# Ten places instead of eight for the cache tiles of the samples' sparse attention, two of them in the layer's input

### Which function is being tuned?

```python
o_cmp, p_cmp = gqa_attend(q, kcmp, vcmp, cmp_end[None, :] <= qpos[:, None])
idx = select_blocks(sel_importance(p_cmp.sum(axis=2), n_sel), qpos, n_sel)
o_slc = selected_attend(q, qpos, kb, vb, idx)          # kb, vb: past and new rows in blocks of 64
o_win = gqa_attend(q, kw_ext, vw_ext, window_mask(qpos, kpos))[0]
o_nsa = gate[..., 0:1] * o_cmp + gate[..., 1:2] * o_slc + gate[..., 2:3] * o_win
mixed = jnp.concatenate([a_out, o_nsa.reshape(b, t, NSA_WIDTH)], axis=-1) @ w_out
# per layer: x = x + rmsnorm(mixer(rmsnorm(x))), then cross-attention to 256 memory tokens, then SwiGLU
```

### What was edited?

The list of places gets two more, 8 and 9, which lie in `x`; GpSimd writes them once the first norm has read x. x is loaded again by SyncE after the samples' attention, behind the prompt's memory, and the first residual waits for it. The order of the places changes too. The three copies of kept rows go from GpSimd, ahead of the first window tile, to SyncE, behind the fifth scores of the prompt's attention. ScalarE waits for the last values of the window instead of a values tile before it writes `whi` again.

```diff
--- before.py
+++ after.py
@@ -195,7 +195,7 @@
 
 XC = 2
 XW = 4
-SLC_PLACES = [0, 1, 2, 3, 6, 7, 4, 5]
+SLC_PLACES = [0, 1, 2, 3, 7, 8, 9, 6, 4, 5]
 MEM_PLACES = [0, 1, 2, 3, 4, 5, 6, 7, 8, 9, 0, 1, 2, 3, 6, 7]
 PLACE = []
 TURN = []
@@ -210,7 +210,7 @@
         if kind == "cmp":
             s = n % NC
         else:
-            s = MEM_PLACES[n - TILE[kind, 0, "k", 0]] if kind.startswith("mem") else SLC_PLACES[(n - n0) % 8]
+            s = MEM_PLACES[n - TILE[kind, 0, "k", 0]] if kind.startswith("mem") else SLC_PLACES[(n - n0) % 10]
         PLACE.append(s)
         turns[s] = turns.get(s, 0) + 1
         TURN.append(turns[s])
@@ -480,6 +480,9 @@
                 return whi_f[:, :, :].rearrange("p a n -> p (a n)")
             if s == NC + XC + 1 and TILES[n][0] in ("win", "slc"):
                 return sums4[:, 0:2048]
+            if s >= NC + XC + 2 and TILES[n][0] in ("win", "slc"):
+                at = (s - NC - XC - 2) * 2048
+                return x[:, :, :].rearrange("p c t -> p (c t)")[:, at:at + 2048]
             if s >= NC + XC:
                 return swork[:, (s - NC - XC) * 2048:(s - NC - XC) * 2048 + 2048]
             if s >= NC and TILES[n][0].startswith("mem"):
@@ -517,11 +520,18 @@
                     if (name, i) in (("w_out0", 3), ("w_out1", 0)):
 
                         if name == "w_out0":
+                            sp.wait_ge(S("pa_sc"), 5)
+                            sp.dma_start(o["wink_s"], a["winold_k"]).then_inc(S("win_copied"), 16)
+                            sp.dma_start(o["winv_s"], a["winold_v"]).then_inc(S("win_copied"), 16)
+                            sp.dma_start(o["poolold"], a["poolold"]).then_inc(S("win_copied"), 16)
                             sp.wait_ge(S("so_done"), 2)
                         else:
                             sp.wait_ge(S("xf_ready"), 8)
                             sp.wait_ge(S("pool_set"), 5)
                         sp.dma_start(memn, a["mem"]).then_inc(S("mem_loaded"), 16)
+                        if name == "w_out0":
+                            sp.dma_start(x[:, :, 0:TP], a["xp"]).then_inc(S("x_back"), 16)
+                            sp.dma_start(x[:, :, TP:T], a["xs"]).then_inc(S("x_back"), 16)
                     if i == 3 and name == "w_in1a":
 
                         acc_done(sp, ACC["down0"] + 7)
@@ -574,6 +584,8 @@
                     pool.wait_ge(S("pa_pv"), 32)
                 elif s == NC + XC + 1:
                     pool.wait_ge(S("sub_ready"), 32)
+                elif s >= NC + XC + 2:
+                    pool.wait_ge(S("h_ready"), 8)
                 if s >= NC + XC and kind not in ("win", "slc"):
                     acc_done(pool, acc_of(f"xq{kind[3]}", 7))
                 dst = place_of(n)
@@ -629,9 +641,6 @@
                     at += 1
             for n in range(at, TILE["win", 0, "k", 0]):
                 tile(n)
-            pool.dma_start(o["wink_s"], a["winold_k"]).then_inc(S("win_copied"), 16)
-            pool.dma_start(o["winv_s"], a["winold_v"]).then_inc(S("win_copied"), 16)
-            pool.dma_start(o["poolold"], a["poolold"]).then_inc(S("win_copied"), 16)
             for n in range(TILE["win", 0, "k", 0], TILE["mem0", 0, "k", 0]):
                 tile(n)
             for l in range(2):
@@ -933,7 +942,7 @@
                 act.activation(spn[0:TS, :], ps[0:TS, 3, 0:P], ACT.Copy).then_inc(S("spn_trc"), 1)
                 if not hb:
                     soft_first(1)
-            act.wait_ge(S("sv_used"), 9)
+            act.wait_ge(S("sw_pv"), 2)
             for m in range(2):
                 w_hi(WSEG["w_out0"][0] + m)
             act.wait_ge(S("so_done"), 2)
@@ -1177,6 +1186,8 @@
             def residual_between(name, r, between):
 
                 inverse(name)
+                if r == 0:
+                    dve.wait_ge(S("x_back"), 32)
                 dve.wait_ge(S("y_ready"), Y_DONE[r])
                 for c in range(8):
                     w_next(between, c)
```

### Where does the old version spend its time?

How to read it: one execution, slowest core, us unless ns; L and a number is a source line. 1 busy time by engine, 2 the same in 40 slices (tenths; PEclk the granted TensorE clock), 3 DMA queues, 4 the chain that set the end, 5 groups by cost and what they waited for, 6 DMA issues and landing times.

```text
span 1886.2 us, 32191 instructions
## 1 busy us (share of the span) xinstructions
PE 1784.0 (95%) x13639; PEld 1631.4 (86%) x13639; DVE 933.4 (49%) x1392; ACT 689.7 (37%) x1158; POOL 209.9 (11%) x198
## 2 busy tenths in 40 slices
PE   5998987899999999999999998899999999999996
PEld 4786555698977999999999998898969999999996
DVE  5894974447442644444312766646433644444223
ACT  2113754555234432222222428545244422222221
POOL 2451003221210000000000010113001000000000
PEclk9998999999999999999999999999999999999998
DMA  7897018745461122222222222536432222222221
GB/s 260 337 391 282 1 68 325 289 169 177 169 257 46 56 90 89 89 89 83 87 85 92 62 81 72 186 110 236 164 128 90 65 82 87 89 89 87 83 92 67
DMA packets 59656, 254.75 MB, mean 135 GB/s; under 512 B 10224, under 2 KB 10624, under 8 KB 45904
## 3 DMA queue, kind: packets, MB, share of 16 engines
q1 hardware_dynamic: 40320, 135.39, 21.9%
q0 software_dynamic: 14656, 109.53, 14.5%
q10 hardware_dynamic: 4576, 8.34, 1.2%
HBM read 244.89 MB, written 12.68 MB: 137 GB/s over the span
## 4 chain that ended last, share of the span: by engine, by line
PE 83%; DVE 9%; ACT 3%; DMA 3%; issue 1%; POOL 1%; SPq 0%; DVEq 0%; ACTq 0%; POOLq 0%
PE ps L1684 80%; PE ps L2018 2%; DMA mc<-in_cmpv,idx 1%; DVE small L1341 1%; DVE wring_r L1215 1%; ACT whi_r L723 1%; DVE work L1351 1%; DVE work L1170 1%; ACT work L923 1%; DMA big<-in_slck,idx 1%; DVE x L1175 1%; DVE mc L1645 1%; PE ps L1931 0%; DMA big<-in_mem 0%; DMA cst<-in_const 0%
## 5 line engine op out<-in xcount | busy, mean ns | idle before, releaser
L1684 PE MATMUL ps<-work_r,whi_r 128*128 128x272 f32 x4352 | 754.9, 290 | 17.7 <-DVE wring_r L1215 7.7
L1684 PEld LDWEIGHTS ps<-work_r,whi_r 128*128 128x128 f32 x4352 | 628.3, 189 | 28.8 <-issue 11.6
L723 ACT ACTIVATE whi_r<-wring 128x1024 fp32r<-128x1024 f32 (+1 forms) x232 | 242.4, 1045 | 783.6 <-PE ps L1684 782.4
L1684 PE MATMUL ps<-work_r,wring_r 128*128 128x272 f32 x2432 | 508.6, 290 | 0.0
L1215 DVE TENSOR_TENSOR wring_r<-wring,whi_r 128x1024 fp32r<-128x1024 f32 (+1 forms) x232 | 281.2, 1212 | 417.0 <-ACT whi_r L723 416.8
L1684 PEld LDWEIGHTS ps<-work_r,wring_r 128*128 128x128 f32 x2432 | 383.4, 190 | 0.0
L1684 PE MATMUL ps<-mc_r,whi_r 128*128 128x272 f32 x1216 | 246.4, 288 | 0.0
L598 POOL TENSOR_TENSOR sums<-sums 128x544 f32<-128x544 f32 (+1 forms) x60 | 83.9, 1399 | 1084.3 <-ACT sums L677 1082.8
L1684 PE MATMUL ps<-big_r,whi_r 128*128 128x272 f32 (+1 forms) x960 | 193.9, 287 | 0.0
L1684 PEld LDWEIGHTS ps<-mc_r,whi_r 128*128 128x128 f32 x1216 | 189.1, 188 | 0.2
L1684 PEld LDWEIGHTS ps<-big_r,whi_r 128*128 128x128 f32 x960 | 151.4, 189 | 0.6 <-DVE wring_r L1215 0.4
(11 more groups left out here) (314 smaller groups left out, 1983.6 us busy)
## 6 DMA issues: line engine op xcount, KB each, us to landing
wring<-w_ffn SPq DMA_DIRECT2D x88, 512.0 KB, 3.7
wring<-w_down SPq DMA_DIRECT2D x32, 512.0 KB, 3.6
mc<-in_memk POOLq DMA_DIRECT2D x12, 1024.0 KB, 9.3
wring<-w_w_out SPq DMA_DIRECT2D x16, 512.0 KB, 3.8
wring<-w_mk SPq DMA_DIRECT2D x16, 512.0 KB, 3.6
wring<-w_mv SPq DMA_DIRECT2D x16, 512.0 KB, 3.7
wring<-w_xq SPq DMA_DIRECT2D x16, 512.0 KB, 3.7
wring<-w_xo SPq DMA_DIRECT2D x16, 512.0 KB, 3.7
```

Source lines behind the costliest of these rows:

```text
L723: act.activation(dst, src, ACT.Copy).then_inc(S("w_hi"), 1)
L1684: return pe.matmul(out, lhsT, rhs, start=start, stop=stop, **kw)
```

### How fast was the old version?

| | before |
|---|---|
| median of 3 runs | 1891.04 us (1890.7 to 1891.56) |
| span of the profiled execution | 1886.2 us |
| TensorE busy | 1784.0 us (95%) |
| VectorE, ScalarE, GpSimd busy | 933.4, 689.7, 209.9 us |
| moved by the GpSimd queue q0 | 109.53 MB |
| share of TensorE, of DMA in the chain that ended last | 83%, 3% |

### What was expected?

The prediction took TensorE in the samples' attention to be bound by waits for cache tiles lacking a free place. It summed 1891.0 - 5.9 (earlier keys landing), copies nothing and reload even, to 1885.1 us, range 1882.5 to 1888.5.

### Did it help?

Faster: a run takes 0.6% less time than it did.

The changed kernel took 1881.42 us, the median of four runs (1878.98 to 1885.25), against 1891.3 us of the kernel before beside them (four runs, 1890.7 to 1892.65). Two later timings of the same kernel gave less gain: 1885.73 us against 1892.08 (0.9962, 0.9949 to 0.9975) and 1884.21 against 1891.94 (0.9963, 0.9947 to 0.9979).

A forecast was written before the change was run, and what follows sets the result against it.

The forecast's parts named there:

- The landing: Second half of the samples' attention: the fourth keys tile goes out at 317.20, lands at 324.6 instead of 330.47, 5.9 us earlier.
- the length of the waits: TensorE's waits for tiles in the samples' attention, 7.8 us together, were the most that more places could give back.
- The copies: Copies of kept rows only leave a busy stretch of the queues for a quiet one; nobody waits for them, given nothing.
- The reload of the layer's input: Behind the prompt's memory load in the same queue, it should run after it; taken as even.
- a rival: The reload shares the transfer with the prompt's memory, doubling its 9.41 us: 9.4 us lost, about 1894.5 us; chance of slower 0.05.

The follow-up runs named there:

- the second and the third execution: Profiled executions of the changed kernel timed again without edit: medians 1885.73 us against 1892.08 and 1884.21 us against 1891.94 of the kernel before.

### Why the direction was right and the size too small

**The main cause.** Two more places let the loads of the second half's keys go out sooner, and the stage of the samples' attention became 7.0 us shorter. The first timing showed a gain of 9.9 us, the forecast was 5.9; the stage accounts for 1.1 of the 4.0 us between them, and the rest is scatter (below). Four executions with ten places take 52.2 to 52.4 us from the first issue behind the used values to the load of the prompt's memory; two with eight places and no other edit in the stage take 59.1 and 59.4 us. Ten places without the moved copies gave the same ratio as the whole change (0.9963 beside 0.9962), and the moved copies alone gave 0.9999. The 7.0 us consist of 5.26 us from an earlier landing and 1.76 us from TensorE's clock behind it.

**The landing: right, 0.6 us too much.** The prediction said that the load which ends the wait would go out in the second slot behind the used values instead of the fourth, and land 5.9 us sooner. It does go out there. It took 7.9 to 8.0 us in four executions where the prediction took 7.4 from a load in the same slot before. From the first issue behind the values to the first turn on the last tile it is 9.3 us (317.89 to 327.19) instead of 14.56 (315.96 to 330.52): 5.3 us.

**What failed: the wait was priced by its length alone.** The prediction said that what follows in that half is TensorE's own work, which was right, but it took that work to have the same length as before: a change of its length stood in the sum at nothing, without a reason, and the length of the waits, 7.8 us, was called the most to be gained. That missing term measured 1.8 us. Before, TensorE was busy 1.12 us of the last 4 us of the wait, and behind the wait its granted clock was 0.53 for 4 us, near the lower of its two levels (1.2 of 2.4 GHz); the 20 transposes there took 4.22 us. With ten places the clock is 1.00 in the 4 us behind the wait and the same 20 take 2.40 us. This repeats: 1.00 in all four executions with ten places, 0.53 and 0.54 in the two with eight and no other edit in the stage. The kernel before, ahead of the end of the wait and behind it, then the changed kernel behind it (stretch, length, TensorE busy, granted clock, DMA share, GB/s):

```profile
326.52:330.52 4.00, 1.12 (x5) 0.62 1.01 426
330.52:334.52 4.00, 4.00 (x20) 0.53 1.01 426
```

```profile
327.19:331.19 4.00, 4.00 (x34) 1.00 1.00 418
```

From the last turn to the last values the stretch shrank from 36.24 to 34.48 us. The kernel before with extra transposes in these waits, its loads untouched, had a clock of 1.00 behind them and 34.43 us for this stretch. So it is the idle time ahead, not the places, that sets the clock there. That kernel as a whole was not faster (1893.7 against 1892.08 us, ratio 1.0008, 0.9997 to 1.002); in its one trace it was 0.5 us, 0.7 us and 1.2 us longer elsewhere, for reasons not shown. So the 1.8 us are shown for the stretch, and not by any time of a whole kernel.

The Trainium skill, "TensorE: Matmul & The Clock Gate", Part 1, says that the slow clock is the idle state and that activity lifts it. The trace agrees: 0.53 behind the sparse stretch, 1.00 when that was filled.

**What is left: scatter, and a range too narrow for it.** The 7.0 us of the stage would have given about 1884 us, and the median of all 16 runs of the changed kernel lies there (1884.4 us, 7.4 us below the kernel before). Times of whole kernels cannot tell 7.0 us from the forecast 5.9: the intervals of the two later timings run from 4.7 to 9.6 us and from 4.0 to 10.0 us of gain. It is the traces that tell them apart. The first four had a median of 1881.42, since two of them were 1878.98 and 1879.24; none of the other twelve ran below 1881.05. Single runs of one kernel lie up to 9 us apart, in the changed one (1878.98 to 1887.48) and in the kernel before (1887.42 to 1896.41). The prediction had three runs of the kernel before, 1890.7 to 1891.56 us, and gave scatter no term. That the measured median fell below the range is thus mostly the draw of the first four runs. Why those two were lowest is open. No trace of them is kept. The mean granted clock of each run is: it was 0.990 in the run of 1878.98 us, the highest of the 16, but 0.986 in the one of 1879.24 us, within the range of the other fourteen (0.983 to 0.988). Part of the scatter can be seen. Rows of the chain in two executions of the changed kernel, in layer 1 (start, us, what):

```profile
1179.90 12.28 PE ps L1695 x96
...
1200.40 49.09 PE ps L1695 x364
```

```profile
1179.09 12.28 PE ps L1695 x96
...
1200.86 45.79 PE ps L1695 x360
```

From the start of the first row to the end of the second it is 69.59 us in the one and 67.56 us in the other, for the same work; the mean granted clock of the stretch is 0.95 and 0.97. So 2 us of the difference between these two executions (1885.25 and 1882.33 us) lie in this stretch, and its clock is lower in the slower one. It is not the only place: a third execution was no faster than the first (1885.77 us) though the stretch took 67.50 us in it, at a clock of 1.00.

**The copies: right.** The later copies of kept rows were given nothing, and with them alone moved the kernel took 1892.18 us against 1892.08 (ratio 0.9999, 0.9989 to 1.001).

**The reload of the layer's input: right.** It was taken to run behind the prompt's memory in the same queue, against a rival by which both would share the transfer and double its 9.41 us. The memory's load took 9.61, 9.38, 9.59 and 9.73 us in the four executions with the reload, against 9.41 before, and the larger part of the reload landed 15.5 us after its issue, behind it (destination, engine, size, us to landing):

```profile
x<-in_xp SPq DMA_DIRECT2D x1, 2048.0 KB, 15.5
...
big<-in_mem SPq DMA_DIRECT2D x1, 1024.0 KB, 9.6
```

The Trainium skill, "DMA: Bandwidth & Descriptors", "Queues, rings and completion order", says that on each engine descriptors of a ring are consumed in order, and these landings agree: the memory's comes after 9.6 us, those of the reload's two parts after 15.5 and 16.6 us.

**A small piece was given back.** In the cross-attention of layer 0 the changed kernel waits for the samples' memory values, which the kernel before does not (waits of TensorE, 480 to 640 us):

```profile
PE ps L1695 <- DMA work<-in_memv: 0.8, 1, 0.8
PE ps L1695 <- DMA mc<-in_memv: 0.4, 1, 0.4
```

It is 1.2 us here, 0.3 and 1.7 us in the second and the third execution and 0.2 us in the one without the moved copies. In the first of these the loads of the memory values landed later after the same order of issues (13.1 against 11.8 us for those into `work`). What delays them was not tried; the prediction had no term for it.

### What carries over to other kernels?

When loads go out in a fixed order, count for each wait which slot behind its release the last needed load has, before and after; that gave the landing to within 0.6 us. Price a wait of TensorE with the stretch behind it as well: compare the same instructions' time and the granted clock there with a stretch that has no wait ahead. And set the range by the scatter of many runs, not by the spread of three.

### What was not expected of the hardware?

A wait of TensorE for tiles, 5.7 us in three pieces, was followed by 4 us at a granted clock of 0.53 and cost 1.8 us more than its length. Runs of one kernel lay up to 9 us apart (39 runs, not all on one chip, 1887.42 to 1896.41 us; on one chip alone 12 runs, 1887.42 to 1896.12 us). Copies of 4 MB between places in memory, moved from a stretch with the DMA engines 0.99 busy (100 to 150 us) to one that was idle before (0.00 from 180 to 200 us, 0.01 from 200 to 215), changed nothing that can be measured.
